# Second feed-forward output of a conditioned hybrid layer: the four sample tiles as seven block products, weights split one half row at a time, sums on GpSimd

**Profiler page.** The page is one execution under the profiler, slowest core; times in us unless marked ns, Lnnn a source line. Parts: engine busy times, 40 slices in busy tenths (PEclk is TensorE's granted clock), DMA queues, the critical chain, the costliest instruction groups (busy, mean ns, idle before and its releaser), DMA issues.

```text
span 1290.3 us, 23138 instructions
## 1 busy us (share of the span) xinstructions
PE 1271.7 (99%) x8909; PEld 1221.2 (95%) x8909; DVE 929.5 (72%) x1537; ACT 553.6 (43%) x920; POOL 99.9 (8%) x81
## 2 busy tenths in 40 slices
PE   9999999999999999999999999999999999999998
PEld 7889999999999999999999899999999999988886
DVE  5668877787887864666899867557988877771424
ACT  6514543445532224664433554336544343451223
POOL 0000000000000000002433663000000000000000
PEclk9999999999999999999999999999999999999999
DMA  9771423232476745348864552242243423274222
GB/s 372 296 271 31 117 78 98 69 94 63 142 219 189 217 119 142 89 116 192 246 201 100 146 157 83 66 71 78 66 129 97 142 72 98 65 185 103 71 83 98
DMA packets 238101, 170.02 MB, mean 132 GB/s; under 512 B 46305, under 2 KB 209606, under 8 KB 236998
## 3 DMA queue, kind: packets, MB, share of 16 engines
q1 hardware_dynamic: 234964, 165.51, 43.2%
q0 software_dynamic: 1440, 2.62, 1.5%
q10 hardware_dynamic: 1618, 0.81, 0.2%
HBM read 154.32 MB, written 19.83 MB: 135 GB/s over the span
## 4 chain that ended last, share of the span: by engine, by line
PE 80%; DVE 8%; DMA 5%; issue 3%; ACT 2%; POOL 2%; SPq 0%; POOLq 0%; DVEq 0%; ACTq 0%
PE ps L1043 32%; PE ps L850 26%; PE ps L1473 11%; PE ps L1420 3%; DMA d_ex<-d_gc 2%; PE ps L973 1%; DMA w_raw<-in_w_ffn_in 1%; PE ps L1406 1%; DVE cv L2513 1%; DVE w_lo L2109 1%; DVE sub_tmp L2633 1%; DMA cw_raw<-in_w_ada 1%; DVE pn L2178 1%; PE ps L918 1%; POOL Rc L3054 1%
## 5 line engine op out<-in xcount | busy, mean ns | idle before, releaser
L1512 ACT ACTIVATE w_hi<-w_raw 128x1024 fp32r<-128x1024 f32 (+1 forms) x101 | 105.1, 1041 | 308.2 <-PE ps L850 163.4
L2109 DVE TENSOR_TENSOR w_lo<-w_raw,w_hi 128x1024 fp32r<-128x1024 f32 (+1 forms) x101 | 125.5, 1243 | 126.5 <-ACT w_hi L1512 124.4
L850 PE MATMUL ps<-h_hi,w_hi 128*128 128x320 f32 x736 | 171.8, 315 | 0.7 <-DVE w_lo L2109 0.6
L850 PE MATMUL ps<-h_lo,w_hi 128*128 128x320 f32 x736 | 169.5, 311 | 0.0
L850 PE MATMUL ps<-h_hi,w_lo 128*128 128x320 f32 x736 | 169.2, 311 | 0.0
L850 PEld LDWEIGHTS ps<-h_hi,w_hi 128*128 128x128 f32 x736 | 123.6, 189 | 5.1 <-issue 4.9
L1043 PE MATMUL ps<-T_hi,S_hi 128*128 128x320 f32 x408 | 126.0, 309 | 0.0
L1043 PE MATMUL ps<-T_hi,S_lo 128*128 128x320 f32 x408 | 126.0, 309 | 0.0
L1043 PE MATMUL ps<-T_lo,S_hi 128*128 128x320 f32 x408 | 125.9, 309 | 0.0
L850 PEld LDWEIGHTS ps<-h_hi,w_lo 128*128 128x128 f32 x736 | 124.6, 189 | 0.0
L850 PEld LDWEIGHTS ps<-h_lo,w_hi 128*128 128x128 f32 x736 | 124.3, 189 | 0.0
(11 more groups left out here) (393 smaller groups left out, 2896.3 us busy)
## 6 DMA issues: line engine op xcount, KB each, us to landing
w_raw<-in_w_ffn_in SPq DMA_DIRECT2D x50, 512.0 KB, 4.8
cw_raw<-in_w_ada SPq DMA_DIRECT2D x40, 512.0 KB, 4.3
w_more<-in_w_ffn_in SPq DMA_DIRECT2D x34, 512.0 KB, 4.9
ada_w<-in_w_ada SPq DMA_DIRECT2D x16, 1024.0 KB, 8.8
w_raw<-in_w_ffn_out SPq DMA_DIRECT2D x30, 512.0 KB, 3.8
w_raw<-in_w_mix_in SPq DMA_DIRECT2D x28, 512.0 KB, 4.5
w_raw<-in_w_ffn_out SPq DMA_DIRECT2D x16, 448.0 KB, 3.9
w_raw<-in_w_mix_out SPq DMA_DIRECT2D x8, 512.0 KB, 3.8
```

Source lines behind the costliest of these rows:

```text
L850: last = pe.matmul(to[a_slot][b], w, m[:, k0 + k, part[b]], start=start and k == 0 and n == 0, stop=stop and k == kt - 1 and n == 2)
L1512: nc.scalar.activation(w_hi[:, slot, 0:kt * P], w_raw[:, slot, 0:kt * P], ACT.Copy).then_inc(hi_ready, 1)
L2109: nc.vector.tensor_tensor(w_lo[:, slot, 0:kt * P], w_raw[:, slot, 0:kt * P], w_hi[:, slot, 0:kt * P].bitcast(F32), ALU.subtract).then_inc( ...
```

**Old kernel.**

| | before |
|---|---|
| measured time, median of 3 | 1291.76 us |
| the profiled execution, its span | 1290.3 us |
| TensorE busy | 1271.7 us, 99% |
| VectorE busy | 929.5 us, 72% |
| ScalarE busy | 553.6 us, 43% |
| GpSimd busy | 99.9 us, 8% |
| granted TensorE clock, mean | 0.999 |

**Computes.**

```python
D_MODEL, D_FF, SEQ, DEC_SEQ = 1024, 2816, 128, 512

def _swiglu(h, w_in, w_out):
    a, b = jnp.split(h @ w_in, 2, axis=-1)
    return (jax.nn.silu(a) * b) @ w_out
...
    x = x + gt2 * m
    h = _rmsnorm(x, norm_ffn2) * (1 + sc3) + sh3
    x = x + 0.5 * gt3 * _swiglu(h, w_ffn2_in, w_ffn2_out)   # the change acts on this @ w_out
...
    y_prompt = _rmsnorm(xp, norm_final)
    y_sample = _rmsnorm(xs, norm_final)
```

**Modification.** The product of the four sample tiles with rows 0 to 15 of g is taken as a 2x2 block product: the sample columns of g (two tiles a block, eight rows of g a block) by the weight rows 0 to 7 and 8 to 15, halves of 512 columns. It is computed with seven block products instead of eight. Four of them (`four`) come first, then two that complete the left half (`left`), with the context tile beside them, then rows 16 to 21 in the plain way for all five tiles (`plain`), then the seventh product (`right`) and the plain rows of the right half. The sums of blocks of g and of weight rows are made on GpSimd (`s_sums`, `s_last`, `w_sums`, `w_last`). Each 128x512 operand, a weight row's half or such a sum, is split for itself into a ring of four slots; raw halves come into eight slots. The products that belong to more than one output block are taken out of PSUM by ScalarE and VectorE between `four` and `left` (`combine`), and GpSimd multiplies them by the gate and adds them to x (`fold`). GpSimd also takes over the multiplication of the left half by the final gain, which was VectorE's.

```diff
-UPC = KF // 2
-OB = ((4, 5, 6, 7, 0), (1, 2, 3, 4, 5))
+NH = 8
+NPL = KF - 2 * NH
+OB = ((0, 4, 5, 6, 7), (1, 2, 3, 0, 4))
+BX, BY, BZ, BW = (4, 5), (0, 1), (6, 7), (2, 3)
+
+
...
+def w_block(n):
+
+    if n < 3 * NH:
+        k, j = divmod(n, 3)
+        return ((k, 1), (NH + k, 1), (k, 0))[j]
+    n -= 3 * NH
+    c, n = divmod(n, 2 * NH + NPL)
+    return (n // 2 + NH * (n % 2) if n < 2 * NH else n, c)
+
+
...
+R_ALL = 7 * NH + 2 * NPL
...
+        def operand(p):
+
+            if p < 4 * NH:
+                k, j = divmod(p, 4)
+                return ((w_raws[(3 * k + 2) % 8], raw_in(3 * k + 2)), (T2s[k], t2_rdy(k)), (T3b[k % 2], t3_rdy(k)),
+                        (T1b[k % 2], t1_rdy(k)))[j]
+            if p < 7 * NH:
+                k, j = divmod(p - 4 * NH, 3)
+                if j == 2:
+                    return T2s[k], t4_rdy(k)
+                n = r_left(k, j)
+            elif p < p_right(0, 0):
+                n = r_plain(0, p - p_plain(0, 0))
+            else:
+                n = r_right(0, 0) + p - p_right(0, 0)
+            return w_raws[n % 8], raw_in(n)
 
...
             def load_out_rows():
 
-                for q in range(2 * UPC):
-                    c, i = divmod(q, UPC)
-                    sp.wait_ge(lo_ready, U_F2O + q - 1)
-                    sp.dma_start(w_raw[:, q % 2, :].rearrange("p (k f) -> p k f", k=2),
-                                 w_out_v[1][:, 2 * i:2 * i + 2, OW * c:OW * c + OW]).then_inc(w_in[q % 2], 16)
-                    if q == 2:
+                sp.wait_ge(st_rows, 16 * (GROUPS_DN + 2 + KD + 2))
+                for n in range(R_ALL):
+                    if n == 4:
+                        sp.wait_ge(pr_done, LAST + 5)
+                    if n == 6:
+                        sp.wait_ge(*c12_rdy(SE[1] - 1))
+                    m = n - 8
+                    if 0 <= m < 3 * NH:
+                        k, j = divmod(m, 3)
+                        sp.wait_ge(*(t1_rdy, t3_rdy, t1_rdy)[j](k))
+                        if j == 2:
+                            sp.wait_ge(*lo_of(p_four(k, 0)))
+                    elif 3 * NH <= m < r_plain(0, 0):
+                        k, j = divmod(m - 3 * NH, 2)
+                        sp.wait_ge(*lo_of(p_left(k, j)))
+                        if j == 1:
+                            sp.wait_ge(*t4_rdy(k))
+                    elif m >= r_plain(0, 0):
+                        sp.wait_ge(*lo_of(m - r_plain(0, 0) + p_plain(0, 0)))
+                    row, c = w_block(n)
+                    sp.dma_start(w_raws[n % 8][:, :], w_out_v[1][:, row, OW * c:OW * c + OW]).then_inc(fr_in[n % 8], 16)
...
-            def out_rows(units, c, t, part=None):
-
-                bank, f0, f1 = (OB[c][t], 0, OW) if part is None else (6 + part, OW // 2 * part, OW // 2 * part + OW // 2)
-
-                for q in units:
-                    i = q % UPC
-                    for k in range(2):
-                        if q < UPC and t == 0:
-                            pe.wait_ge(g_rdy, KF + 2 * i + k + 1)
-                        gh, gl = (g[:, 2 * i + k, t * P:t * P + P] for g in (g2_hi, g2_lo))
-                        wh, wl = (w[:, q % 2, OW * k + f0:OW * k + f1] for w in (w_hi, w_lo))
-                        first = i == 0 if part is None else q == units[0]
-                        end = i == (UPC - 3 if c == 1 and t == NC - 1 and part is None else UPC - 1)
-                        for n, (g, w) in enumerate(((gh, wh), (gl, wh), (gh, wl))):
-                            last = pe.matmul(ps[bank][:, 0:f1 - f0], g, w, start=first and k == 0 and n == 0,
-                                             stop=end and k == 1 and n == 2)
+            def stripe(p, bank, gh, gl, start=False, stop=False, f0=0, f1=OW):
+
+                wh, wl = (w[p % 4][:, f0:f1] for w in (ring_hi, ring_lo))
+                for n, (g, w) in enumerate(((gh, wh), (gl, wh), (gh, wl))):
+                    last = pe.matmul(ps[bank][:, 0:f1 - f0], g, w, start=start and n == 0, stop=stop and n == 2,
+                                     skip_group_check=True)
                 return last
+
+            def block_rows(k, i, a, low):
+
+                at = slice(P * a, P * a + P)
+                return gs_hi[:, k, i, at], low[:, at]
+
+            def first_tile(k, half):
+
+                return gs_hi[:, k, 3, P * half:P * half + P], g2_lo[:, k + NH * half, 0:P]
+
+            def four(k):
+
+                lows = (g2_lo[:, k, P:3 * P], xs_lo[:, k, 2 * P:4 * P], g2_lo[:, k, 3 * P:5 * P], xs_lo[:, k, 0:2 * P])
+                for j, (i, banks) in enumerate(((0, BX), (3, BY), (1, BZ), (2, BW))):
+                    p = p_four(k, j)
+                    pe.wait_ge(*lo_of(p))
+                    if j < 2:
+                        pe.wait_ge(*rows_of(2 * k + j))
+                    for a in range(2):
+                        if k == 0 and j % 2 == 1:
+                            pe.wait_ge(*((c11_rdy, u2_rdy), (c21_rdy, c12_rdy))[j // 2][a](SE[1] - 1))
+                        last = stripe(p, banks[a], *block_rows(k, i, a, lows[j]), start=k == 0, stop=k == NH - 1)
+                    last.then_inc(fo_mm, 1)
+
+            def left(k):
+
+                p = p_left(k, 0)
+                pe.wait_ge(*lo_of(p))
+                pe.wait_ge(*rows_of(2 * NH + 2 * k + 1))
+                if k == 0:
+                    pe.wait_ge(fe_rdy, FE + 1)
+                stripe(p, BY[0], *first_tile(k, 0), start=k == 0).then_inc(fo_mm, 1)
+                pe.wait_ge(*lo_of(p + 1))
+                if k == 0:
+                    pe.wait_ge(fp_rdy, FP + 2)
+                stripe(p + 1, BY[0], *first_tile(k, 1))
+                for a in range(2):
+                    last = stripe(p + 1, BX[a], *block_rows(k, 0, a, g2_lo[:, NH + k, P:3 * P]))
+                last.then_inc(fo_mm, 1)
+                pe.wait_ge(*lo_of(p + 2))
+                if k == 0:
+                    pe.wait_ge(fe_rdy, FE + 4)
+                for a in range(2):
+                    last = stripe(p + 2, BZ[a], *block_rows(k, 1, a, g2_lo[:, NH + k, 3 * P:5 * P]))
+                last.then_inc(fo_mm, 1)
+
+            def right(k):
+
+                p = p_right(k, 0)
+                pe.wait_ge(*lo_of(p))
+                if k == 0:
+                    pe.wait_ge(fe_rdy, FE + 6)
+                stripe(p, BY[1], *first_tile(k, 0), start=k == 0).then_inc(fo_mm, 1)
+                pe.wait_ge(*lo_of(p + 1))
+                if k % 4 == 0:
+                    pe.wait_ge(*rows_of(4 * NH + NPL + k // 4))
+                stripe(p + 1, BY[1], *first_tile(k, 1))
+                for a in range(2):
+                    last = stripe(p + 1, BW[a], *block_rows(k, 2, a, s4_lo[k // 4][:, k % 4, :]))
+                last.then_inc(fo_mm, 1)
+
+            def plain(c, t, r, **more):
+
+                at = slice(P * t, P * t + P)
+                return stripe(p_plain(c, r), more.pop("bank", OB[c][t]), gp_hi[:, r, at], g2_lo[:, 2 * NH + r, at], **more)
 
             for ready in (c11_rdy, u2_rdy, c21_rdy, c12_rdy):
                 pe.wait_ge(*ready(SE[1] - 2))
-            for q in range(2 * UPC - 2):
-                c, i = divmod(q, UPC)
-                pe.wait_ge(lo_ready, U_F2O + q + 1)
+            for k in range(NH):
+                four(k)
+            for k in range(NH):
+                left(k)
+            for r in range(NPL):
+                pe.wait_ge(*lo_of(p_plain(0, r)))
+                pe.wait_ge(*rows_of(4 * NH + r))
                 for t in range(NC):
-                    if q == 0 and t == NC - 1:
-                        pe.wait_ge(*c11_rdy(SE[1] - 1))
-                    if q == UPC and t < 3:
-                        pe.wait_ge(*(u2_rdy, c21_rdy, c12_rdy)[t](SE[1] - 1))
-                    if q == UPC and t >= 3:
+                    last = plain(0, t, r, stop=r == NPL - 1)
+                    if r == NPL - 1 and t < NC - 1:
+                        last.then_inc(oc_done, 1)
+                last.then_inc(fo_mm, 1)
+            for k in range(NH):
+                right(k)
+            for r in range(2):
+                pe.wait_ge(*lo_of(p_plain(1, r)))
+                for t in range(NC):
+                    if r == 0 and t >= 3:
                         pe.wait_ge(*out_read(t - 3))
-                    last = out_rows((q,), c, t)
-                    if i == UPC - 1 and t < NC - 1:
-                        last.then_inc(oc_done, 1)
-                last.then_inc(mm_done, 1)
-            last_two = (2 * UPC - 2, 2 * UPC - 1)
-            pe.wait_ge(lo_ready, U_F2O + 2 * UPC - 1)
-            for t in range(2):
-                out_rows(last_two[:1], 1, t)
-            pe.wait_ge(lo_ready, U_F2O + 2 * UPC)
+                    last = plain(1, t, r, start=r == 0 and t >= 3, stop=r == 1 and t == NC - 1)
+                last.then_inc(fo_mm, 1)
+            for r in (2, 3):
+                pe.wait_ge(*lo_of(p_plain(1, r)))
+                for t in range(2):
+                    plain(1, t, r)
```

(319 more changed lines are left out.)

101 lines of the change are left out of this document (77 added, 24 removed).

**Estimate beforehand.** The prediction took TensorE to bound the output product: 1291.8 us, less 10.7 us for 48 matmuls removed, plus 2.4 us of short waits, gives 1283.5 us, between 1280.3 and 1291.0.

**After the run.** New time over old: 1.0221, so slower.

The change made the kernel slower: 1320.1 us, the median of 4 runs (1319.14 to 1325.3), beside 1291.78 us for the kernel before; ratio 1.0221, 95% interval 1.0196 to 1.0247. The forecast was 1283.5 us.

What follows compares the result with a forecast made beforehand.

Steps and rivals of the forecast that it cites:

- The saving: Output product: 128 stripes become 112, so 48 matmuls at 0.223 us go, 10.7 us, all on the path.
- nothing behind the last matmul would change: End of the kernel: the tail behind the last matmul stays as it was.
- The step that failed: First stage, each row: TensorE 5.35 us against VectorE 4.1, ScalarE 3.7 and GpSimd 3.9 to 5.5 us, each compared separately.
- all waits together: Output product: some short waits expected, 2 to 3 us in sum, most at the change of stages.
- The same step in the second stage: Second stage, each row: 4.0 us of TensorE against about 3.3 us of VectorE, plus 4.1 us of combinations at its start.
- The other side: First two stages: VectorE and GpSimd slow each other, a subtraction takes 1.0 us, 13 us more, end 1296 us; chance a tenth.

**Why the prediction was wrong.**

**The main cause.** VectorE and GpSimd do not work side by side when VectorE's instruction has both inputs in SBUF and GpSimd's reads SBUF: they take turns. The change gave GpSimd 49 such operations of 128x512 in the output product, seven of 128x1024 ahead of it and one in it, and VectorE's subtractions, which feed every operand to TensorE, stood still meanwhile. A subtraction of 128x512 went from 0.68 to 1.78 us beside a GpSimd sum. The first stage (four of the block products) took 60.2 us where its matmuls need 43.5, the second 46.8 us where they need 32.6. With GpSimd's operations cut to 16 of their columns and nothing else shortened, the same stages took 45.4 and 33.8 us and the kernel 1287.16 us, against 1291.05 us before in the same set of runs, where the kernel as changed took 1320.1 us against 1291.78 us.

The Trainium skill states it: in "SBUF — State Buffer", section "Who interferes with whom", a VectorE instruction with two SBUF inputs contends with a GpSimd instruction that reads SBUF, and not with one that only writes it, and it calls the shared port an exclusive lock. The traces agree on each point: 1.78 against 0.68 us beside a sum, 0.815 us (unchanged) for the 640-column subtraction beside memsets, and 0.69 us for a product whose second input lies in PSUM, which ran while GpSimd did (three more of these, at 1278.55, 1281.46 and 1284.37 us, lie wholly inside a GpSimd instruction and took 0.68 us). The first of them is seen in the changed kernel at 1275 us, VectorE and then GpSimd, where the step behind it, with both inputs in SBUF, ends 0.54 us after GpSimd:

```profile
1275.47 0.69 DVE L3280 TENSOR_TENSOR moved<-ps,gb 128x512 f32<-128x512 f32 x1
1276.19 1.23 DVE L3285 TENSOR_TENSOR yo<-yo,moved 128x512 f32<-128x512 f32 x1
...
1275.58 1.30 POOL L3574 TENSOR_TENSOR yo<-yo,nf_b 128x512 f32<-128x512 f32 x1 [39.25 <-ACT sa L2288]
```

**The saving was right.** The forecast took 48 matmuls away at 0.223 us, 10.7 us. They went. The pace was read slightly low: the 146.99 us of the chain were divided by 660 matmuls, and the row counts 648, all of full width (the ones of half width come behind). That gives 0.227 us and a saving of 10.9 us. It also said that nothing behind the last matmul would change, and the tail was alike: from the first multiplication by the gate after the chain left TensorE to the end 9.1 us in both.

**The step that failed** compared each engine by itself with TensorE's pace: 4.1 us of VectorE and 3.9 to 5.5 us of GpSimd for a row of the first stage (24 matmuls, six subtractions, three GpSimd sums), both near or under 5.35 us, and so put all waits together at 2 to 3 us. Since the two take turns, the numbers to add were VectorE's 6 x 0.60 us and the 1.10 us that each GpSimd sum keeps VectorE out, 3.3 us: 6.9 us. The same step in the second stage set 4.0 us of TensorE against 3.3 us of VectorE and left GpSimd's share out. In the trace the eight rows of that stage took 46.8 us, 5.9 us each, with waits of up to 2.4 us for VectorE's subtractions. For the input products ahead of the output product, where the first sums of blocks of g run, the forecast had no term; they cost 5.2 us.

**The other side was named and priced too low.** The forecast's strongest rival was this contention, with a subtraction of 1.0 us, 13 us in the two stages, an end at 1296 us, and a chance of one in ten. The two stages lost 16.7 + 14.2 = 30.9 us. The price was in the trace of the kernel before. The forecast took 1.30 to 1.82 us for the same shape as GpSimd's own spread; with no VectorE instruction beside it, GpSimd takes 1.26 to 1.27 us there, and the mean of 1.82 us mixes instructions of 1.29 us with three of 2.27 and 2.28 us that started beside a VectorE subtraction of 128x1024. The other way round, such a subtraction, 1.24 us on average, lasted 4.00 us beside GpSimd's products (the kernel before, VectorE and then GpSimd):

```profile
614.50 4.00 DVE L2109 TENSOR_TENSOR w_lo<-w_raw,w_hi 128x1024 fp32r<-128x1024 f32 x1 [0.27 <-ACT w_hi L1512]
...
614.28 1.88 POOL L3028 TENSOR_TENSOR qgp<-qkv,Erow 128x512 f32<-128x512 f32 x1
615.54 1.87 POOL L3029 TENSOR_TENSOR kep<-qkv,Erow 128x512 f32<-128x512 f32 x1
```

**A stop, and the clock behind it.** Of the first stage's 16.7 us a part is one stop: TensorE stood still from 1146.9 to 1151.7 us, at the second row, behind a GpSimd sum of 128x1024 (2.83 us) that held back a subtraction (2.88 us) and two more VectorE instructions queued behind it (1.88 and 1.75 us). The granted clock then read 0.50, the 1.2 GHz level, against 1.00 later (each line: the stretch, its length, busy time of TensorE, of its weight loads, VectorE, ScalarE and GpSimd, granted clock, DMA share, GB/s):

```profile
1151.60:1155.00 3.40, 3.31 (x8) 2.64 (x9) 3.40 (x5) 0.29 (x1) 1.47 (x2) 0.50 1.01 230
1160.00:1170.00 10.00, 9.93 (x42) 7.17 (x40) 10.00 (x11) 5.80 (x10) 6.31 (x4) 1.00 0.93 197
```

Matmuls of 512 columns started every 0.43 us in the first of these and every 0.23 us once the clock was back; over the eleven or so that ran so it cost some 11 x 0.20 = 2.2 us.

**Ahead of the output product.** It began 6.3 us later than before. Matmul by matmul, the changed kernel was 1.2 us late when GpSimd's first sum of blocks of g started at 1023.67 us. It lost 4.2 us from 1026 to 1038 us, beside four such sums of 128x1024, and 1.0 us from 1077.7 to 1080 us, behind three more that ran from 1068 to 1076 us; between the two groups and after them it lost nothing. The same contention shows in VectorE's durations: four subtractions of 128x512 from 1023.88 to 1035.02 us took 2.49 to 2.88 us each instead of 0.68. With narrow GpSimd operations the output product began 0.7 us earlier than in the kernel before. Of the first 1.2 us, which came before any GpSimd work of the change, the cause is open.

**Not the amount of work on VectorE.** With the 32 sums of weight rows on VectorE instead of GpSimd the kernel took 1312.29 us, 1.7% over the kernel before where the change is 2.2% over it. A row of nine VectorE instructions took 5.64 us, one of six with three GpSimd sums beside them 6.90 us. It is still slower than before, as TensorE's 5.4 us are exceeded and the multiplications by the gate and additions to x stay on GpSimd in the second stage, which took 46.1 us.

**Not something special in the change's layout.** In the kernel before, with nothing changed but 68 GpSimd multiplications on a scratch tile, the 640-column subtractions went from 0.82 to 1.53 us and the time to 1311.64 us; with memsets in their place they stayed at 0.815 us and the time was 1291.55 us.

**What stays open.** Of the 10.9 us that the matmuls are worth, the kernel with narrow GpSimd operations shows 7.5 us between the profiled spans and about 4 us between the medians (its profiled run, 1284.64 us, was one of its fastest). In the span 1.9 us went in the first stage, 1.1 in the second and 1.2 behind them, and 0.7 was gained ahead. In the first stage loads of single weight rows came late (ScalarE waited 9.0 us for them in all); that they cost TensorE the 1.9 us was not tried. The 1.2 us behind the two stages are a slower pace without any wait: most of it lies in the rows taken in the plain way, where a matmul started every 0.233 us instead of 0.227, alike in the changed kernel and with narrow GpSimd operations. So GpSimd is not the cause of that; what is, no run shows.

**What to carry to other kernels.**

Before work is moved from VectorE to GpSimd, count the two as one engine wherever VectorE's instructions have two SBUF inputs and GpSimd's read SBUF: a 128x512 sum cost 1.10 us of both on GpSimd and 0.60 us on VectorE. Take the sum over the densest stretch, not over a stage: 68 operations beside a VectorE that was busy 57 of 147 us still cost 20 us, since most of VectorE's slack lay later. Work for a GpSimd that must run beside VectorE is work that reads nothing from SBUF, or runs where VectorE's second input comes from PSUM.

**What the runs showed of the hardware.**

- The wait for the other engine lies inside the recorded duration of the instruction (1.78 instead of 0.68 us) and not in the idle time before it, so VectorE looks busy: 57.6 of 57.6 us from 1136.4 to 1194 us of the changed kernel. Its duration per shape shows it, its busy share does not.
- With both queues full the engines alternated one by one in the kernel before with added multiplications: VectorE started a 640-column subtraction and GpSimd a multiplication every 1.58 us, where they take 0.82 and 1.04 us alone. It is not always one by one: the subtraction of 4.00 us in the kernel before, from 614.50 us, ended 1.09 us behind the second of two GpSimd products.
- Beside subtractions of 128x512 GpSimd is slowed less than VectorE: its sums of weight rows took 1.29 us at best and 1.51 to 1.73 us on average, where VectorE's subtractions went from 0.68 to 1.78 us.
- One GpSimd sum of 128x1024 (2.87 us, from 1073.40 us of the changed kernel) made a VectorE instruction of 0.68 us last 2.50 us, and TensorE waited 1.0 us behind it.
